# Loading the first choices of a combine stage three tiles ahead, with a count for each tile

### What is the reference?

```python
u2 = _layer_norm(x) * (1.0 + scale2) + shift2
y = _hier_moe(u2, ...)                 # sum over the token's two chosen experts
x = _layer_norm(ALPHA * x + gate2 * y, ln2_w[l], ln2_b[l])
```

### What does the change do?

The accumulating load of tile n is issued by GpSimd after the root of tile n - 3 and its add; the first three are issued at once. Each load has its own count, kept in six semaphores that are taken over from earlier stages (the counts of the input weights and the first count of the modulation weights, each at 16 when the stage begins). The roots of the last three tiles follow at the end. The loads of `ln2_w` and `ln2_b` start after unit 44 of units 0 to 46, not after the last one, and VectorE waits for the scaled `ln2_w` in `f_in` of the first tile, not ahead of the first add. The sync queue's loads of the second choices and the stores are as before.

```diff
@@ -294,7 +294,7 @@
 
         d_cp, cp_from = d_xf[3], 16
         d_u2, d_w, d_g, d_y = sems("d_u2", 2), sems("d_w", NSLOT), sems("d_g", 2 * NUG), sems("d_y", 4)
-        d_ln2, d_acc, d_yb, d_out = sem("d_ln2"), sems("d_acc", NT // 4), sems("d_yb", 6), sems("d_out", 6)
+        d_ln2, d_acc, d_yb, d_out = sem("d_ln2"), d_win + d_ada[0:1], sems("d_yb", 6), sems("d_out", 6)
 
         mm_ada, mm_xT, mm_p, mm_band, mm_wp, mm_kq, mm_perm = (sem(n) for n in ("mm_ada", "mm_xT", "mm_p", "mm_band", "mm_wp", "mm_kq", "mm_perm"))
         mm_v, mm_sc, mm_kT, mm_kv, mm_g, mm_out, mm_roT = (sem(n) for n in ("mm_v", "mm_sc", "mm_kT", "mm_kv", "mm_g", "mm_out", "mm_roT"))
@@ -1288,7 +1288,8 @@
             st3 = lambda n, i: stat[:, 192 + n * 4 + i:193 + n * 4 + i]
 
             def f_add(n):
-                dve.wait_ge(d_acc[n // 4], 64)
+
+                dve.wait_ge(d_acc[n % 6], 16 + 16 * (n // 6 + 1))
                 dve.wait_ge(d_yb[n % 6], 16 * (n // 6 + 1))
                 dve.scalar_tensor_tensor(out=acc[n], in0=yb_[n % 6], scalar=1.0, in1=acc[n], op0=ALU.mult, op1=ALU.add, accum_out=st3(n, 0)).then_inc(v_add, 1)
                 dve.wait_ge(v_add, n + 1)
@@ -1296,6 +1297,8 @@
 
             def f_in(n):
                 dve.wait_ge(a_q3, n + 1)
+                if n == 0:
+                    dve.wait_ge(a_ln2w, 1)
                 ln_sums(192 + n * 4, 0, NT + n, LN_EPS / (ALPHA * ALPHA))
                 if n >= 6:
                     dve.wait_ge(d_out[n % 6], 16 * (n // 6))
@@ -1306,7 +1309,6 @@
                 dve.wait_ge(v_p2, NT + n + 1)
                 dve.scalar_tensor_tensor(out=ot[n % 6], in0=ot[n % 6], scalar=st3(n, 3), in1=ln2b_b, op0=ALU.mult, op1=ALU.add).then_inc(v_o, 1)
 
-            dve.wait_ge(a_ln2w, 1)
             for n in range(NT):
                 f_add(n)
                 if n:
@@ -1516,8 +1518,11 @@
             for i in range(4):
                 pool.wait_ge(d_y[i], 16 * len(range(i, 2 * NU, 4)))
             for n in range(NT):
-                pool.dma_start(out=acc[n], in_=ytok[n * 128:(n + 1) * 128, :], accum_op=ALU.add).then_inc(d_acc[n // 4], 16)
-            for n in range(NT):
+                if n >= 3:
+                    root(192 + (n - 3) * 4, 0, NT + n - 3)
+                    pool.wait_ge(v_add, n - 2)
+                pool.dma_start(out=acc[n], in_=ytok[n * 128:(n + 1) * 128, :], accum_op=ALU.add).then_inc(d_acc[n % 6], 16)
+            for n in range(NT - 3, NT):
                 root(192 + n * 4, 0, NT + n)
 
 
@@ -1552,7 +1557,8 @@
                 sp.dma_start(out=xin2[t % 2], in_=x[t * 128:(t + 1) * 128, :]).then_inc(d_x[t % 2], 16)
             sp.wait_ge(mm_o, NT)
             sp.dma_start(out=trif, in_=c_tri).then_inc(d_tri, 16)
-            sp.wait_ge(mm_y, 2 * NU)
+
+            sp.wait_ge(mm_y, 2 * (NU - 3) + 2)
             sp.dma_start(out=ln2w_b, in_=ln2w.partition_broadcast(128)).then_inc(d_ln2, 16)
             sp.dma_start(out=ln2b_b, in_=ln2b.partition_broadcast(128)).then_inc(d_ln2, 16)
             for i in range(4):
```

### What does the profiler show before the change?

One profiled execution on the slowest core, in us unless ns is written; L12 is line 12 of the kernel. 1 busy time (PEld: TensorE's weight loads), 2 busy tenths in 40 slices (PEclk: granted clock), 3 DMA queues, 4 the chain that ended last, 5 costly groups with the idle time before them and its releaser, 6 DMA issues.

```text
span 1137.3 us, 16511 instructions; the slowest of 8 cores (1074.7 to 1137.3 us)
## 1 busy us (share of the span) xinstructions
PE 733.4 (64%) x5308; PEld 500.9 (44%) x5308; DVE 582.8 (51%) x1111; ACT 299.2 (26%) x470; POOL 460.2 (40%) x476
## 2 busy tenths in 40 slices
PE   0246987889955975796434977888778779880000
PEld 0223554545522543464333655665555556560000
DVE  4144364575836675688462434434343344460777
ACT  2324635545312332233000211211111121110222
POOL 3212554552211133233245445556465556535222
PEclk9988988989986876787577888989898889895555
DMA  9996058699992126975403599999999998519984
GB/s 174 194 196 131 20 125 136 94 122 131 111 120 102 38 56 112 184 149 104 66 0 72 103 225 267 254 261 194 197 192 210 218 196 150 109 31 218 257 283 163
DMA packets 47570, 169.58 MB, mean 149 GB/s; under 512 B 19450, under 2 KB 20218, under 8 KB 39936
## 3 DMA queue, kind: packets, MB, share of 16 engines
q0 software_dynamic: 36544, 133.39, 63.2%
q1 hardware_dynamic: 10944, 35.14, 9.6%
HBM read 263.46 MB, written 74.45 MB: 297 GB/s over the span
## 4 chain that ended last, share of the span: by engine, by line
PE 31%; DMA 29%; DVE 16%; issue 11%; POOL 7%; ACT 3%; another core or an unknown queue 1%; DVEq 1%; POOLq 0%; SPq 0%; ACTq 0%
DMA ytok<-M 10%; DMA M<-u2d,M 7%; PE pp L373 6%; PE pp L643 6%; DMA M<-w_ada 5%; PE pp L383 4%; DMA M<-ytok 4%; DMA M<-x 2%; PE pp L549 2%; PE pp L656 2%; POOL RC L1337 2%; PE pp L629 2%; DVE M L1269 2%; PE pp L567 2%; DVE M L1293 1%
## 5 line engine op out<-in xcount | busy, mean ns | idle before, releaser
L643 PE MATMUL pp<-M 128*128 128x256 bf16 x1504 | 198.4, 295 | 5.2 <-issue 3.9
L643 PEld LDWEIGHTS pp<-M 128*128 128x128 bf16 x1504 | 157.1, 106 | 38.1 <-issue 9.5
L1337 POOL TENSOR_TENSOR RC<-RC 128x1 f32<-128x1 f32 x64 | 73.6, 1150 | 230.7 <-DVE RC L896 229.6
L1513 POOL DMA_INDIRECT ytok<-M x94 | 95.0, 1011 | 165.2 <-DVE M L1269 140.8
L1269 DVE SCALAR_TENSOR_TENSOR M<-pp,M,G 128x1024 f32<-128x1024 f32 x94 | 116.8, 1279 | 69.0 <-DMA ytok<-M 61.8
L629 PE MATMUL pp<-RC,M 128*128 128x128 bf16 x752 | 63.9, 245 | 74.5 <-DMA M<-u2d,M 56.6
L835 ACT ACTIVATE M<-pp 128x1024 bf16<-128x1024 bf16 x47 | 48.1, 1024 | 238.2 <-PE pp L629 203.7
L1284 DVE TENSOR_TENSOR M<-pp,M 128x512 bf16<-128x512 f32 x47 | 32.5, 690 | 152.8 <-remote 82.9
L1498 POOL DMA_INDIRECT M<-u2d,M x94 | 96.7, 1028 | 32.5 <-issue 25.1
L373 PE MATMUL pp<-M 128*128 128x512 bf16 x384 | 101.4, 415 | 3.2 <-ACT M L693 3.2
L629 PEld LDWEIGHTS pp<-RC,M 128*128 128x128 bf16 x752 | 54.3, 110 | 92.7 <-issue 87.2
(11 more groups left out here) (202 smaller groups left out, 1206.8 us busy)
## 6 DMA issues: line engine op xcount, KB each, us to landing
M<-w POOLq DMA_DIRECT2D x24, 1536.0 KB
M<-x SPq DMA_DIRECT2D x26, 512.0 KB, 4.4
M<-w_ada POOLq DMA_DIRECT2D x12, 1024.0 KB, 22.7
wbf<-w POOLq DMA_DIRECT2D x8, 1536.0 KB, 34.6
M<-wbf POOLq DMA_DIRECT2D x8, 1536.0 KB
M<-ytok SPq DMA_DIRECT2D x16, 512.0 KB, 6.8
M<-ytok POOLq DMA_DIRECT2D x16, 512.0 KB, 25.7
out<-M SPq DMA_DIRECT2D x16, 512.0 KB, 3.1
```

The source lines that it names most:

```text
L643: q = pe.matmul(pb(2 + a)[:, fc * 256:(fc + 1) * 256], lhsT=ws[sl][:, k, fc * 128:(fc + 1) * 128], rhs=uTg[s % 2][:, k, :], start=(k == 0) ...
L1337: pool.tensor_tensor(out=stat[:, c0 + 3:c0 + 4], in0=stat[:, c0 + 3:c0 + 4], in1=negh[:, 0:1], op=ALU.pow).then_inc(g_rs[kind], 1)
L1513: pool.indirect_dma_start(out=ytok, out_offset=bass.IndirectOffsetOnAxis(ap=sidx[:, col:col + 1], axis=0), in_=yst[n % 4], in_offset=None, ...
```

### How long did it take before?

| what | value |
|---|---|
| time, median of 3 runs | 1126.0 us (1122.03 to 1130.42) |
| profiled execution, its own time | 1138.88 us |
| its span, core 1, the slowest | 1137.3 us |
| spans of the eight cores | 1074.7 to 1137.3 us |
| busy: TensorE, VectorE, ScalarE, GpSimd | 733.4, 582.8, 299.2, 460.2 us |
| shares of the chain that ended last | TensorE 31%, DMA 29%, VectorE 16%, issue 11%, GpSimd 7% |
| DMA busy share, last four of 40 slices | 0.9 or more, 0.9 or more, 0.8, 0.4 |

### What did the forecast say?

It took the last stage's adds to be paced by a load loop or the bytes: 1039.6 + 15 x 4.9 + 12.0 = 1125 us (1133 at 5.4) against 1137.3, with LayerNorm loads worth 1 or 2 more. Forecast 1116 us, 1105 to 1126.

### What happened to the run time?

Run time went down by 1.3%.

| | before | changed |
|---|---|---|
| median, 6 runs each | 1128.2 us (1122.0 to 1164.5) | 1118.1 us (1107.4 to 1190.2) |
| ratio to before | | 0.9874, 95% interval 0.9828 to 0.9920 |
| profiled execution: span of the slowest core | 1137.3 us (core 1) | 1115.1 us (core 5) |
| shares of the chain: TensorE, DMA, VectorE | 31%, 29%, 16% | 33%, 28%, 15% |

A forecast was written before the change was run, and what follows sets the result against it.

The forecast's parts named there:

- The earlier first add: Last stage: first add needs one accumulating load, not four, so it starts near 1039.6 us, 8.6 us sooner.
- The issue three ahead: Last stage: load n issued after add and root of tile n - 3, which adds a loop of 14.7 us.
- a loop of add, root, issue and landing: Between the adds: issue at about 5 us plus 9.6 us to land, about 14.7 us for three tiles.
- 4.9 us a tile: Spacing of the last stage's adds, from about 14.7 us for three tiles; 15 x 4.9 enters the forecast's total.
- the bytes: Last stage: three transfers of 0.52 MB a tile at 290 GB/s take 5.4 us, or a little less.
- The LayerNorm rows, 1 or 2 us: Ahead of the last stage: earlier LayerNorm loads may free the last scatter by another 1 or 2 us.
- The way to slower: Last stage: loads land in 14 us, not 9.6, 6.4 us a tile, end near 1136 us; slower by over 1%: 0.07.
- The chances: Whole kernel: 0.43 faster by over 1%, 0.5 within 1%, 0.07 slower by over 1%.
- The sum: Profiled span: 1039.6 + 15 x 4.9 + 12.0 = 1125 us, 1133 at 5.4; 4 to 12 us below 1137.3.

### Why was the prediction right, and where its reasons were not?

The forecast was 1116 us between 1105 and 1126, and the changed kernel took 1118.1, with a ratio of 0.9874 (0.9828 to 0.9920). The gain comes from the last stage, which became 12.5 us shorter as a mean over the eight cores; what runs ahead of it kept its time (last scatter issued at 996.1 and 995.8 us on the mean).

**The main cause.** From the first accumulating load to the last add the DMA engines have some 85 us of work, and the changed kernel keeps them full for it: mean share 1.00 over 85.3 us on its slowest core, where the kernel before took 95.3 us at 0.91. Two parts of the change do this together. The stretch, as a mean over the eight cores, was

| first choices issued | first add after four loads | first add after one load |
|---|---|---|
| all 16 at once | 94.6 us (the kernel before) | 91.5 us (its own count for each tile, nothing else) |
| a few tiles ahead | 92.0 us (five ahead) | 85.0 us (five ahead), 84.8 us (three ahead, the changed kernel) |

The lower row also has the LayerNorm rows loaded earlier; with these put back, three ahead took 84.1 us, so they don't make the difference. Either part alone is worth about 3 us, both together 9.6 to 9.8. All 16 at once fill GpSimd's queue, which then moves a packet for each of the sync queue's (576 against 575 in 15.8 us with the counts alone changed), though each tile needs two transfers of the sync queue for one of GpSimd's. VectorE waits for second choices (15.1 us in that kernel), and later the DMA engines run at 0.72. A late first add starves them at the other end: loads and stores hang on adds, and with five loads ahead and the first add held back for four of them the share fell to 0.73 for the 18 us behind it.

**The earlier first add, 8.6 us by the forecast.** The size was about right: the first add moved from 18.4 to 10.5 us after the first load, 7.8 us. That it is a saving by itself was wrong: with the counts alone the first add came 8.0 us sooner, the adds then took 81.1 instead of 76.2 us, and the kernel's time stood at 1.0017 of before (0.9938 to 1.0096).

**The issue three ahead, taken as a cost.** This is the step that failed. The forecast named in one sentence that the loads no longer fill the queue, gave that no time, and charged the issue three ahead with a loop of add, root, issue and landing, 14.7 us for three tiles. The loop doesn't set the pace: with five tiles ahead first add to last took 74.6 us, with three 74.2. And the pacing is not a cost but a gain as large as that of the earlier first add: once each load had its own count, issuing three ahead took 7.2 us from between the adds (81.1 us with 16 at once, 73.9 with three ahead, the LayerNorm loads in the same place), and once the loads were paced, the early first add took 7.0 us from the whole (92.0 to 85.0).

**4.9 us a tile.** The forecast put the adds this far apart by the loop. The measured mean is 74.2 / 15 = 4.95 us, so the number held, but by luck: the loop that gave it doesn't bind. What binds is the forecast's other reason, the bytes, of which it said that three transfers a tile at about 290 GB/s take 5.4 us, or a little less. The changed kernel moved 302 to 307 GB/s from 18 us after its first add to its last, and part of the loads land ahead of the first add. With half of each store left out first add to last fell from 74.2 to 67.2 us.

**The LayerNorm rows, 1 or 2 us.** About right: from the last scatter to the first load are 2.8 us in place of 5.5. With these loads put back after the last unit it was 5.2, and the stage as a whole 1.7 us longer than in the changed kernel.

**The way to slower**, loads that land in 14 us and adds every 6.4, did not come. On the slowest core single loads took up to 16.3 us to land, but the median was 9.3, and with five tiles ahead in place of three first add to last stayed at 74.6 us.

**The chances** put most on a time within 1% (0.50) and 0.43 on faster by more. The ratio's middle is 1.3% faster, and its interval spans the 1%. The sum gave 4 to 12 us from the first load on, where 9.7 were measured, and 1 to 2 us ahead of it for the rows, where it was 2.8; both came out above the middle, and together they are 1.1% of the time before. That the sum came out is luck in part: its 4.9 us came from a loop that doesn't bind, and it counted the early first add in full, which only the pacing, booked as a cost, made possible.

### What carries over to other kernels?

A transfer issued early wasn't free here, where the DMA engines are the bound: it took turns with one that was wanted at once, and the capacity that it used early lay idle later. Before moving a load earlier or letting it start sooner, multiply DMA share by length over the whole stage: if the product stays the same from version to version, look for the stretch where the share drops, and let each queue's requests keep the ratio in which the compute uses them. Test the parts of such a change together as well as singly, since two that gain about 3 us each may, as here, gain nearly 10 as a pair.

### What did the runs show of the hardware?

An accumulating packet holds a DMA engine about twice as long as a plain one of the same size. With a count for each load and all 16 issued at once, over 15.8 us in which both queues had work, GpSimd's queue moved 576 packets (2.10 MB) at 68.4% of the time of 16 engines and the sync queue 575 (2.09 MB) at 36.5%. That is 0.684 x 15.8 x 16 / 576 = 0.30 us a packet against 0.16 us, both of about 3.6 KB. So the 8.4 MB of first choices cost about as much of the DMA engines as the 16.8 MB of second choices and stores; in the changed kernel the two queues took 52.4% and 52.2% from 1067 to 1087 us.

The kernels' traces point to the accumulating, and not to GpSimd's queue as such. Early in the kernel before, that queue loads rows of `x` as they are, without adding (core 0, 63.5 to 65.0 us, only that queue at work; packets, MB, share of 16 engines):

```profile
q0 software_dynamic: 162, 0.49, 105.0%
```

That is 51 us of one engine for each MB, some short packets among them, against 82 for the accumulating loads and 44 for the sync queue's transfers.

The turns of the two queues go by packets and not by bytes. At 10 to 13 us of core 4 of the kernel before, where GpSimd's queue loads wide rows and the sync queue short ones, each moved 68 packets, one ten times the bytes of the other:

```profile
q0 software_dynamic: 68, 0.51, 92.9%
q1 hardware_dynamic: 68, 0.05, 6.4%
```
